# A decoder layer on eight cores: the first x tile and the first two weight pieces loaded whole instead of in column halves

### Which function is being tuned?

```python
def reference(x, positions, attn_norm_gain, w_in, ...):
    h = x                                      # (1, 2048, 1024) float32
    hn = rms_norm(h, attn_norm_gain[0])
    proj = hn @ w_in[0]                        # the combined input projection
    qa, ka, va, qb, kb, vb = split(proj)       # mixer A: window 128; mixer B: dilated windows
    oa = banded_attention(rope(norm(qa)), rope(norm(ka)), va, 127, sinks)
    ob = dilated_attention(rope(norm(qb)), rope(norm(kb)), vb)
    h = h + concat(oa, ob) @ w_out[0]
    hn = rms_norm(h, mlp_norm_gain[0])
    return h + square(relu(hn @ w_up[0])) @ w_down[0]
```

### Which lines change?

The two x halves and the four weight halves become three whole loads, x first. Both runs of transposes of x tile 0 wait for the whole tile, with the gain multiplication of both weight pieces waiting for the whole piece (still its first half on VectorE and its second on GpSimd). The idle transposes, 30 between the two runs of x, 14 behind them and 4 behind the first projection, become one run of 36 ahead of the first projection. The sum of squares of x tile 0 and its inverse root move behind the turning of x tile 1.

```diff
     begin, rest = turn_x(0)
-    steps = [("angles",), ("rope",), ("tables",), ("weigh", 0), ("weigh", 1)]
-    steps += [("scale", 0), ("scale", 1), ("begin", 0), begin, ("begin", 1), ("warm", 30), rest, ("warm", 14), ("chunk", 0, 0)]
-    steps += [("piece", 0), ("piece", 1), ("warm", 4), ("squares", 0), ("x_inv", 0), turn_x(1)[0], ("squares", 1), ("chunk", 0, 1)]
-    steps += [turn_x(1)[1], ("chunk", 1, 0)]
+    steps = [("angles",), ("rope",), ("tables",), ("weigh", 0), ("weigh", 1), ("scale", 0), ("scale", 1)]
+    steps += [begin, ("begin", 0), ("begin", 1), rest, ("warm", 36), ("chunk", 0, 0), ("piece", 0), ("piece", 1)]
+    steps += [turn_x(1)[0], ("squares", 1), ("chunk", 0, 1), ("squares", 0), turn_x(1)[1], ("x_inv", 0), ("chunk", 1, 0)]
...
-        x_begun, w_begun = sem("x_begun"), [sem(f"w_begun{w}") for w in range(2)]
...
-            for cols, x_sem, w_sems in ((FIRST, x_begun, w_begun), (REST, x_landed[0], w_landed)):
-                sp.dma_start(x_tile("rows", 0)[:, cols], x[0][:, cols]).then_inc(x_sem, 16)
-                for w in range(2):
-                    sp.dma_start(stage[:, w, cols], w_in[w][:, cols]).then_inc(w_sems[w], 16)
+            load_x("rows", 0)
+            load_w(0)
+            load_w(1)
...
             def scale_begun(w):
-                dve.wait_ge(w_begun[w], 16)
+                dve.wait_ge(w_landed[w], 16)
...
             def turn_x(j, b):
-                if j == 0 and b == 0:
-                    pe.wait_ge(x_begun, 16)
-                else:
-                    x_arrived(pe, "rows", j)
+                x_arrived(pe, "rows", j)
                 turn(("turn_x", j, b), x_tile("rows", j), BLOCKS * b, BLOCKS)
```

More of the change, by code:

```diff
@@ L709, in sum_squares @@
                 x_arrived(act, "rows", j)
-                if j == 0:
-                    act.wait_ge(x_begun, 16)
                 wait(act, x_sumsq, SUMMED_ACT.index(j))
```

### Where does the old version spend its time?

The page is one execution under the profiler, slowest core; times in us unless marked ns, Lnnn a source line. Parts: engine busy times, 40 slices in busy tenths (PEclk is TensorE's granted clock), DMA queues, the critical chain, the costliest instruction groups (busy, mean ns, idle before and its releaser), DMA issues. The chain is left out here.

```text
span 498.8 us, 9238 instructions; the slowest of 8 cores (494.2 to 498.8 us)
## 1 busy us (share of the span) xinstructions
PE 483.9 (97%) x3513; PEld 456.2 (91%) x3513; DVE 306.8 (62%) x592; ACT 239.5 (48%) x455; POOL 128.7 (26%) x272
## 2 busy tenths in 40 slices
PE   7999998899999999999999999999999999999996
PEld 7999997899999999999999898788899988999885
DVE  4569676567558773488868548274555455554553
ACT  3566844345326452446564343364544455444550
POOL 0287873675333532334303200000000000000000
PEclk9899998999999999999999999999999999999999
DMA  6955832201102110023220231366556665566622
GB/s 118 308 171 195 239 140 85 85 1 44 43 2 88 41 43 1 1 85 126 84 88 1 84 130 42 120 211 205 184 168 195 189 199 178 170 195 190 200 90 84
DMA packets 17755, 60.21 MB, mean 121 GB/s; under 512 B 2224, under 2 KB 2480, under 8 KB 17712
## 3 DMA queue, kind: packets, MB, share of 16 engines
q1 hardware_dynamic: 17712, 59.63, 37.7%
HBM read 58.57 MB, written 1.05 MB: 120 GB/s over the span
## 5 line engine op out<-in xcount | busy, mean ns | idle before, releaser
L1152 PE MATMUL proj_ps<-w_hi,xT_hi 128*128 128x256 f32 x456 | 134.4, 295 | 5.4 <-DVE w_lo L933 5.4
L1154 PE MATMUL proj_ps<-w_hi,xT_lo 128*128 128x256 f32 x456 | 129.7, 284 | 0.0
L1153 PE MATMUL proj_ps<-w_lo,xT_hi 128*128 128x256 f32 x456 | 129.7, 284 | 0.0
L1152 PEld LDWEIGHTS proj_ps<-w_hi,xT_hi 128*128 128x128 f32 x456 | 87.9, 193 | 6.6 <-DVE w_lo L933 6.2
L1153 PEld LDWEIGHTS proj_ps<-w_lo,xT_hi 128*128 128x128 f32 x456 | 88.2, 193 | 0.1
L1154 PEld LDWEIGHTS proj_ps<-w_hi,xT_lo 128*128 128x128 f32 x456 | 87.9, 193 | 0.0
L755 ACT ACTIVATE own_rows<-proj_ps,x_inv 128x128 f32<-128x128 f32 (+1 forms) x57 | 21.7, 380 | 60.1 <-PE proj_ps L1154 58.3
L1402 ACT ACTIVATE relu<-up_ps 128x256 f32<-128x256 f32 x28 | 10.8, 384 | 81.6 <-PE up_ps L1280 81.6
L1437 DVE CAST hidden_hi<-hidden 128x256 fp32r<-128x256 f32 x28 | 8.2, 294 | 65.0 <-ACT hidden L1404 65.0
L1417 DVE TENSOR_TENSOR w_lo<-w_stage,w_hi 128x1024 fp32r<-128x1024 f32 x33 | 39.3, 1223 | 4.7 <-ACT w_hi L1383 4.7
L825 POOL TENSOR_TENSOR w_stage<-w_stage,attn_gains 128x1024 f32<-128x1024 f32 (+1 forms) x18 | 34.6, 1939 | 24.3 <-DMA w_stage<-w_in_in 24.3
(11 more groups left out here) (223 smaller groups left out, 1145.9 us busy)
## 6 DMA issues: line engine op xcount, KB each, us to landing
w_stage<-w_up_in SPq DMA_DIRECT2D x32, 512.0 KB, 4.4
w_stage<-w_down_in SPq DMA_DIRECT2D x32, 512.0 KB, 3.4
w_stage<-w_in_in SPq DMA_DIRECT2D x16, 512.0 KB, 5.0
w_stage<-w_out_in SPq DMA_DIRECT2D x8, 512.0 KB, 3.4
probs<-x_in SPq DMA_DIRECT2D x6, 512.0 KB, 10.0
mix<-x_in SPq DMA_DIRECT2D x4, 512.0 KB, 11.1
w_stage<-w_in_in SPq DMA_DIRECT2D x4, 256.0 KB, 8.1
v_b<-x_columns_in SPq DMA_DIRECT2D x2, 512.0 KB, 6.7
```

The lines of the kernel that those rows point to most:

```text
L1152: nc.tensor.matmul(out, xT_hi[:, t, k, :], hi[:, :, k, :], start=(k == 0), stop=False)
L1153: nc.tensor.matmul(out, xT_hi[:, t, k, :], lo[:, :, k, :], start=False, stop=False)
L1154: ins = nc.tensor.matmul(out, xT_lo[:, t, k, :], hi[:, :, k, :], start=False, stop=(k == KT - 1))
```

### What were the times without the change?

| | before |
|---|---|
| time, median of 3 runs | 498.12 us (497.9 to 499.1) |
| the profiled execution: span of the slowest core (core 4) | 498.8 us |
| spans of cores 0 to 7 in it | 497.6, 494.2, 495.9, 496.3, 498.8, 495.7, 498.2, 496.7 us |
| TensorE busy on core 4 | 483.9 us, 97% |
| VectorE, ScalarE, GpSimd busy on core 4 | 306.8, 239.5, 128.7 us |
| first projection matmul starts, cores 0 to 7 | 15.10, 13.64, 13.10, 12.92, 15.96, 14.09, 15.53, 14.19 us |

### What happened to the run time?

Run time stayed within half a per cent, up by 0.30%.

| | before | with the change |
|---|---|---|
| median of 17 executions each | 498.40 us | 500.11 us |
| ratio | | 1.0030, 95% interval 1.0016 to 1.0043 |
| mean span of a core | 495.20 us (33 executions) | 496.11 us (17), 496.16 us (12 more) |
| mean span of the slowest of the 8 cores | 496.86 us (33) | 498.08 us (17), 498.65 us (12) |
| cores with a mean granted clock of 0.994 or less | 6% of 264 | 24% of 136, 25% of 96 |

The change makes the kernel slower by 0.3%, some 1.5 us. The lower four rows come from the span and clock that each core had in each execution; disturbed executions are left out, save one of the twelve, in which the four cores of one die lay at 0.974 to 0.981 (without it the slowest core has 498.39 us, and 17% are at 0.993 or less). In every kernel of this study the time is about 1.78 us above the span of the slowest core.

The account below looks back on a forecast made before the run. TensorE is the bound once data arrives, so the first projection's start and clock count. Starts 0.4 to 2.6 us later, partly given back or taken up, make +1.2 us on the slowest core: 499.3 us, range 497.5 to 501.2.

Parts of the forecast that it names:

- What bounds the stretch: Kernel start: TensorE first waits for data, then is the bound; what counts is the first projection's start and clock.
- What later waits take up: After the first projection: the other cores start 1 to 2 us later, and later waits take up a part.
- When the second weight piece is there: First loads: the whole second piece lands at the stamp of its old second half, about 14.2 us on core 4.
- From there to the projection: Second weight piece to first projection: three half-piece passes of 0.69 us each, 2.2 us with the hand-overs.
- How much later the start is: First projection: 0.4 us later on core 4 (near 16.4), 2.6 on core 6 (about 18.1), 1 to 2 on others.
- What is given back: First projection on core 6: about 1 us returns because its second half no longer waits for its weights.
- The clock: Ahead of the first projection: 36 idle transposes end one to three us before the weights; half clock likely on some cores.
- slower case: Nothing taken up later, first 3 us of projections at half clock on a late core, 1.3 us more: 500.6 us; slower 0.40.

### Why was the prediction right on the whole, and where its steps missed?

The prediction said 499.3 us, within 0.3% at the edge of slower, range 497.5 to 501.2. The measured 500.11 us (ratio 1.0030) lies in the range and on the side to which it leaned, 0.8 us above its figure. Part of that is luck: it took its stamps from an execution in which the data came late, and its errors in part cancelled.

The main cause of the 1.5 us: with the three loads whole, x first, the first projection is no longer held by idle transposes but by the weights. It starts later, TensorE idles ahead of it, and TensorE spends more time at half clock. Three kernels show the parts:

- With whole loads but the old order of work, 44 idle transposes ahead of the first projection, the clock was nearly kept (2% of the cores at a mean clock of 0.993 or less, which takes two stretches at half clock; before 0.4%), and the kernel took 1.0021 of the time (1.0010 to 1.0033). That is the price of a later start, and more than the change's own: its first projections began at 15.2 us on average in its trace, against 14.3 with the change and 13.6 before.
- With the loads left in halves and a gap made by dropping 30 idle transposes the kernel took 1.0029 (1.0010 to 1.0047). That is the price of a gap, here of 1.3 to 5.3 us.
- With the change and 12 more idle transposes, which shorten the wait (0 to 1.92 us in its trace, against 1.05 to 2.29 and 0 to 1.88 in those of the change), cores at 0.993 or less fell from 16% to 2%, and the slowest core from 498.1 and 498.7 us to 497.6, against 496.9 before.

An estimate for the mean core of the change, which lost 0.9 to 1.0 us: the start, 0.7 us later with 0.2 to 0.4 given back behind it, makes 0.3 to 0.5 us. The clock that a core lost (one minus its mean clock, times its span) rose from 1.1 us to 1.7 and 1.9 us; at 1.4 us for each stretch that loses 1.7 us of clock, that makes 0.5 to 0.7 us. So about half of the loss is the start and half the clock. The split is rough: the starts come from single traces, and the ratio with 12 more idle transposes, 1.0014, has an interval from 0.9999 to 1.0030. Open stays which wait loses the clock. The old order of work had waits just as long (0.64 to 2.96 us) and kept it; and of the sixteen traced cores of the change one was at half clock on the first projections and two earlier, on the idle transposes.

The prediction's steps, one by one:

- **What bounds the stretch: right.** The prediction said that the start of the first projection and its clock are what counts. In the nine traces of the study the way from the weight wait at 91 us to the end took 404.4 to 405.4 us on 70 of 72 cores, whatever the kernel.
- **What later waits take up: wrong.** The prediction let them take up a part of the later start. They took up nothing: TensorE waited 0.62 to 0.65 us for weights at 33 us before and 0.59 to 0.61 us after, and 2.28 us near 80 us in both. The waits moved along with the start.
- **When the second weight piece is there: wrong.** The prediction put it at 14.2 us on core 4, and at 15.9 on core 6, the stamps of the old second halves in one trace. Measured after the change: 11.65 and 11.92 us, and 10.4 to 11.9 on all cores in two executions. The trace before was of an execution in which data came late: its mean core span was 496.7 us, that of 33 others 495.2. That the same bytes land at the same stamp was an assumption from one execution, and not a safe one.
- **From there to the projection: mis-sized.** The prediction took three passes of 0.69 us with hand-overs, 2.2 us. Measured 2.8 us. VectorE works in the order of its list: behind the multiplication of the second piece still stood the subtraction of x's first half and that of the first weight piece. On core 4 ScalarE had rounded the second piece at 13.01 us, but VectorE came to its subtraction only at 13.72. The subtraction of the first piece was also slowed by GpSimd, which multiplied from 11.70 to 13.24: it took 0.93 us from 12.87 instead of 0.68, and the two subtractions together 1.53 us. The Trainium skill, page "SBUF — State Buffer", section "SBUF: two separate sides", says that VectorE operations with two SBUF inputs and GpSimd operations that read SBUF take one port pair in turns, each for a whole instruction. The trace agrees: the subtraction that reads one input from PSUM took 0.68 us at 12.27, in the middle of GpSimd's 1.54, and what was left of GpSimd's operation at 12.87, 0.37 us, with two subtractions, 1.28 us where nothing disturbs them, comes to 1.65 us by this estimate, near the measured 1.53.
- **How much later the start is: the two errors cancelled in part.** The prediction had the first projection 0.4 us later on core 4 and 2.6 on core 6, at 16.4 and 18.1 us. Measured after: 14.45 and 14.72 us, mean of the cores 14.27 and 14.35 in two traces. Before, three traces with the same work up to there gave means of 14.32, 12.89 and 13.64. The stamps of the prediction were 2.0 and 3.4 us late; the difference, 1 to 2 us for most cores, was of the right order but too high, as the means differ by 0.7 us.
- **What is given back: right on core 6, smaller on the others.** The prediction took 1 us on core 6, since the second half of the projection then no longer waits. There the stretch from the start to the weight wait at 33 us went from 20.46 to 19.50 us; on the mean of the cores it became 0.2 to 0.4 us shorter (means of 19.89 and 19.71 before, 19.51 after). With whole loads and the old order it was 19.28 us on seven of eight cores, so the new order took some 0.2 us back: the 4 idle transposes that were dropped there are worth 0.5, but a new wait of 0.59 us for the turned half of x tile 1 came in; with that order alone, in the kernel before, the time was 0.9989 (0.9975 to 1.0004).
- **The clock: right, but counted too low.** The prediction let the idle transposes end one to three microseconds ahead of the weights (measured 1.05 to 2.29 us in one execution, 0 to 1.88 in the other), called half clock likely on some cores at 1.3 us each (measured 1.4 us on the one traced core that had it there), and put it mainly into its slower case. It did not reckon with half clock on the idle transposes themselves, which on one core put the projection off by 1 us. Cores with a mean clock of 0.993 or less rose from 0.4% to 14 and 20%; and as the time is that of the slowest of eight, such a loss sets most executions: in 17 of 29 the slowest core was one at 0.993 or less, before in 1 of 33. The mean core lost 0.9 us, the slowest 1.2 to 1.8.

### What carries over to other kernels?

A load cut in pieces pays at the start of a kernel when the work on the first pieces can run while the others travel; idle work on TensorE is then best made long enough to reach the first real product: half clock on the first products cost 1.4 us on a core here, and with 12 more idle transposes 2% of the cores instead of 16% lost the clock twice. Where one engine's idle work hides a chain, count the whole chain with the order of the other engines' lists before that idle work is cut. And a change that moves 1 us on a kernel whose executions scatter by 2 us can't be judged by one trace of each: take the span and clock of every core over many executions, and the trace for the mechanism.

### What did the runs show of the hardware that was not expected?

- A stretch at half clock was nearly always of one length: 3.41 us at 0.50, which is 1.7 us of clock; the only exceptions ahead of the kernel's last microseconds were three of 6.83 us, in the kernel without the 30 idle transposes. It cost 1.3 to 1.6 us when it fell on the first projections (five cores), 1 us on a core where it slowed the idle transposes until they outlasted the weights, and nearly nothing where they had slack behind them.
- Another such stretch falls near 80 us, where every core but one waits 2.27 to 2.29 us for a weight piece: in the profiled execution before, seven of eight cores lost the clock in the stretch from 78 to 97 us, in the one after three. Equal waits, different outcome. The Trainium skill, page "TensorE: Matmul & The Clock Gate", Part 1, says that the monitor behind the gate runs freely and does not start with the kernel. The traces are in line with that: the same wait of 2.28 us was followed by half clock on some cores and not on others.
- The early and the late loss seldom fell on one core: of the 19 traced cores at half clock before 25 us, 4 were so again between 77 and 97 us; of the 53 others, 34. Why was not tried. It means that the share of cores with two stretches counts only some of the early losses.
- VectorE and GpSimd slowed each other even on half a piece: GpSimd's multiplication of 128x512 took 1.04 us alone, 1.54 beside VectorE's, and VectorE's subtraction 0.68 alone and up to 1.52.
- The landing of the first loads scatters. In the two traces of the change the third load of 512 KB was ready at 10.4 to 11.9 us, in two other kernels with the same loads at 10.4 to 13.4. In the three traces of the kernels with six loads of 256 KB, the same bytes, the last could be worked on at 11.9 to 13.3 us on eight of the nine cores that show its stamp, and at 15.9 on the ninth. Whether whole loads land earlier is thus not shown.
